# SwiGLU gate and up tiles as seven block products in place of eight on one Trainium2 core

### Which function is being tuned?

```python
def _swiglu(h, w_gate_up, w_down):
    gu = h @ w_gate_up
    return (jax.nn.silu(gu[..., :D_FF]) * gu[..., D_FF:]) @ w_down
...
        h = _rmsnorm(x, norm_ffn[l]) * (1.0 + sc_f) + sh_f
        x = x + gt_f * _swiglu(h, w_gate_up[l], w_down[l])
```

### What was edited?

In 38 of the 44 pairs (all but the first three of each layer) the silu and the up tile of a pair are taken as a 2 x 2 block matrix: A11, A12 are the silu tile's two slabs, A21, A22 the up tile's, and the tokens are 2 x 2 blocks by input half and token half. Strassen's algorithm in its form with 15 sums makes the four result blocks from seven products. A product is 4 blocks x 3 passes = 12 matmuls of 272 columns, so a pair has 84 matmuls where it had 96. Four weight sums (S1 to S4) are formed for each pair: S1, S2, S4 by DVE in PSUM banks of the mixer part, S3 by POOL in SBUF. ACT makes the high parts of all seven operands; DVE makes the low parts of the four sums and POOL those of the three plain slabs. Four token sums are formed once per layer by DVE and ACT, during the three plain pairs. The sums of products are finished by ACT copies and DVE additions. The slabs of every second pair land in a second set of four raw slots.

```diff
@@ -38,6 +38,7 @@
 SUMS_FILL = (2, 4, 6)
 ROOT_FILL = (7, 6, 5)
 GATE_TURN = 11
+PLAIN_PAIRS = (3, 0)
 P_CONV = 0
...
+    def seven(f, pairs):
+        at = [{} for _ in pairs]
+        parts = []
+        for q, i in enumerate(pairs):
+            parts.append({})
+            for slot, (name, source, first) in enumerate((("A21", 2 * i + 1, 0), ("A22", 2 * i + 1, SLOT_KT),
+                                                          ("A11", 2 * i, 0), ("A12", 2 * i, SLOT_KT))):
+                parts[q][name] = len(loads)
+                loads.append(((f"gu{f}", source), first, SLOT_KT, slot + (SLOTS if q % 2 != f else 0), []))
+        def group(q, kind):
+            at[q][kind] = len(groups)
+            groups.append((kind, parts[q].get(kind), SLOT_KT))
+            for name in {"S1": ("A21", "A22"), "S2": ("A11",), "S3": ("A11", "A21"), "S4": ("A12",)}.get(kind, (kind,)):
+                loads[parts[q][name]][4].append(len(groups) - 1)
+        group(0, "A11")
+        group(0, "S1")
+        for q in range(len(pairs)):
+            for kind in ("S2", "A12", "S3"):
+                group(q, kind)
+            if q + 1 < len(pairs):
+                group(q + 1, "A11")
+                group(q + 1, "S1")
+            group(q, "S4")
+            group(q, "A22")
+        x_side = 1 - side[0]
+        runs.append((list(pairs), at, parts, x_side, len(tiles)))
+        side[0] = (x_side + len(pairs) - 1) % 2
     pair(("rows", 0, ("first", 0)), ("conv", 0, ("first", 1)))
...
@@ -195,20 +237,40 @@
         add("branch2", i, ("branch2", i), H)
     block("out", "out", 0, KD)
     for f in range(2):
-        if f == 0:
-            pair(("silu0", 0, ("gu0", 0)), ("up0", 0, ("gu0", 1)))
-        for i in range(f == 0, KF):
-            add(f"silu{f}", i, (f"gu{f}", 2 * i), KD)
-            add(f"up{f}", i, (f"gu{f}", 2 * i + 1), KD)
+        for i in range(PLAIN_PAIRS[f]):
+            if i == 0:
+                pair((f"silu{f}", 0, (f"gu{f}", 0)), (f"up{f}", 0, (f"gu{f}", 1)))
+            else:
+                add(f"silu{f}", i, (f"gu{f}", 2 * i), KD)
+                add(f"up{f}", i, (f"gu{f}", 2 * i + 1), KD)
+        seven(f, range(PLAIN_PAIRS[f], KF))
         for i in range(KD):
             add(f"down{f}", i, (f"dn{f}", i), KF)
-    return tiles, slabs
-
-
-TILES, SLABS = stream()
+    return tiles, groups, loads, runs
+TILES, GROUPS, LOADS, RUNS = stream()
...
                 def load_slabs(upto):
-                    while at[0] < min(slab_base + upto, slab_end):
+                    while at[0] < min(load_base + upto, load_end):
                         n = at[0]
                         at[0] += 1
-                        sp.wait_ge(split_done, n - SLOTS + 1)
+                        if n - load_base == RUNS[0][2][1]["A21"]:
+                            sp.wait_ge(sig("t_ready"), SLOT_KT)
+                        if before[n] is not None:
+                            lb, prior = divmod(before[n], len(LOADS))
+                            for g in LOADS[prior][4]:
+                                g += lb * len(GROUPS)
+                                sp.wait_ge(ready[g % SLOTS], ready_at(g))
                         load_slab(sp, n)
...
@@ -772,10 +887,28 @@
             def _(pool):
                 for n in range(1, SLOTS if l == 0 else 0):
                     split_slab(pool, n)
+                seven_runs = {g + slab_base: (f, q, kind) for f, run in enumerate(RUNS)
+                              for q, at in enumerate(run[1]) for kind, g in at.items()}
                 for n in range(slab_base + SLOTS, slab_end):
+                    if n in seven_runs:
+                        f, q, kind = seven_runs[n]
+                        if kind[0] == "A":
+                            low_group(pool, n, raw_of(load_of(n)))
+                        if kind == "A11":
+                            parts, at = RUNS[f][2][q], RUNS[f][1]
+                            if q:
+                                prior = slab_base + at[q - 1]["S3"]
+                                pool.wait_ge(ready[prior % SLOTS], ready_at(prior))
+                            elif f == 0:
+                                pool.wait_ge(sig("t_ready"), SLOT_KT)
+                            for name in ("A11", "A21"):
+                                wait_landed(pool, load_base + parts[name])
+                            pool.tensor_tensor(S3, raw_of(load_base + parts["A11"]), raw_of(load_base + parts["A21"]),
+                                               ALU.subtract).then_inc(sig("s3_made"), 1)
+                        continue
                     split_slab(pool, n)
                     for i in range(8):
-                        if n == slab_base + last_slab(BASE["rope"] + i) + SLOTS:
+                        if n == slab_base + last_group(BASE["rope"] + i) + SLOTS:
...
+                def product(n, bank, tokens, fresh):
+                    n += slab_base
+                    pe.wait_ge(ready[n % SLOTS], ready_at(n))
+                    for j in range(SLOT_KT):
+                        for p, (a, b) in enumerate(((0, 0), (0, 1), (1, 0))):
+                            mm = pe.matmul(GP[:, bank, 0:HALF], whl[:, n % SLOTS, a, j * P:(j + 1) * P], tokens(b, j),
+                                           start=fresh and j == 0 and p == 0, stop=j == SLOT_KT - 1 and p == 2,
+                                           skip_group_check=True)
+                    mm.then_inc(slab_done, 1)
+                def seven_products(f):
+                    pairs, at, _, x_side, tile = RUNS[f]
+                    done = PAIR_START[f]
+                    def banks(q):
+                        return (0, 1, 2) if (x_side + q) % 2 == 0 else (3, 2, 1)
+                    def sum_of(s):
+                        return lambda b, j: HT[:, b, s, j, :]
+                    def block_of(half, first):
+                        return lambda b, j: HH[:, b, first + j, half * HALF:(half + 1) * HALF]
+                    def p1(q):
+                        if q:
+                            pe.wait_ge(sig("c21_done"), done + q - 1)
+                        if q < 2:
+                            side = x_side if q == 0 else 1 - x_side
+                            pe.wait_ge(buf_free[side], SIDE[:tile].count(side))
+                        product(at[q]["A11"], banks(q)[0], block_of(0, 0), True)
+                    def p5(q):
+                        if q:
+                            pe.wait_ge(sig("c11_done"), done + q)
+                        product(at[q]["S1"], banks(q)[1], sum_of(0), True)
+                    if f == 0:
+                        pe.wait_ge(sig("t_ready"), SLOT_KT)
+                    p1(0)
+                    p5(0)
+                    for q in range(len(pairs)):
+                        x, w, y = banks(q)
+                        pe.wait_ge(sig("p1_copied"), done + q + 1)
+                        product(at[q]["S2"], x, sum_of(1), False)
+                        if q:
+                            pe.wait_ge(sig("c12_done"), done + q)
+                        else:
+                            pe.wait_ge(buf_free[1 - x_side], SIDE[:tile].count(1 - x_side))
+                        product(at[q]["A12"], y, block_of(0, SLOT_KT), True)
+                        pe.wait_ge(sig("u1_copied"), done + q + 1)
+                        product(at[q]["S3"], x, sum_of(2), False)
+                        if q + 1 < len(pairs):
+                            p1(q + 1)
+                            p5(q + 1)
+                        pe.wait_ge(sig("p5_copied"), done + q + 1)
+                        product(at[q]["S4"], w, block_of(1, SLOT_KT), False)
+                        pe.wait_ge(sig("c22_done"), done + q + 1)
...
@@ -1266,8 +1468,9 @@
                     mm.then_inc(sig("ada_turned"), 1)
                 two_tiles()
                 drain(BASE["down0"])
-                drain(BASE["silu1"], sig("act_ready"), KF)
-                drain(BASE["down1"])
+                seven_products(0)
+                drain(BASE["down1"], sig("act_ready"), KF)
+                seven_products(1)
                 drain(len(TILES), sig("act_ready"), KF)
                 x_sums()
...
+                def token_sums(j):
+                    t = T_SUMS[j % 2]
+                    both = slice(j, j + SLOT_KT + 1, SLOT_KT)
+                    if j:
+                        dve.wait_ge(sig("t_value"), j)
+                    if j >= 2:
+                        dve.wait_ge(sig("t_ready"), j - 1)
+                    k.link(dve.tensor_tensor(brt[:, 24:26, :], HH[:, 0, both, :].bitcast(F32), HH[:, 1, both, :].bitcast(F32),
+                                             ALU.add))
+                    k.settle()
+                    k.link(dve.tensor_tensor(t[:, 0:4:2, :], H_PAIR[:, :, 1, :], H_PAIR[:, 0, :, :], ALU.subtract))
+                    k.settle()
+                    k.link(dve.tensor_tensor(t[:, 1, :], t[:, 2, :], H_PAIR[:, 0, 0, :], ALU.add))
+                    k.settle()
```

(250 more changed lines are left out.)

141 lines of the change are left out of this document (93 added, 48 removed).

### Where does the old version spend its time?

The page is one execution under the profiler, slowest core; times in us unless marked ns, Lnnn a source line. Parts: engine busy times, 40 slices in busy tenths (PEclk is TensorE's granted clock), DMA queues, the critical chain, the costliest instruction groups (busy, mean ns, idle before and its releaser), DMA issues. The chain is left out here.

```text
span 2649.2 us, 47857 instructions
## 1 busy us (share of the span) xinstructions
PE 2503.4 (94%) x20318; PEld 2394.6 (90%) x20318; DVE 1028.9 (39%) x1463; ACT 455.7 (17%) x856; POOL 1580.2 (60%) x1308
## 2 busy tenths in 40 slices
PE   6989999989999999999989899999899998999997
PEld 4879898979999999999978799889899897999997
DVE  4654414150843542222255634241427445222223
ACT  3422222121021110000034222311211212000001
POOL 2553334557456867777755442446565586777775
PEclk8989999999999999999989899999999999999999
DMA  8730113212423612322265210142241242223222
GB/s 333 250 96 29 33 45 103 78 60 88 116 65 104 241 65 88 87 91 88 86 227 183 71 36 29 48 120 72 64 140 49 61 153 67 89 85 92 89 84 78
DMA packets 167044, 263.93 MB, mean 100 GB/s; under 512 B 14128, under 2 KB 83376, under 8 KB 165040
## 3 DMA queue, kind: packets, MB, share of 16 engines
q1 hardware_dynamic: 166832, 260.88, 30.5%
HBM read 239.65 MB, written 21.17 MB: 98 GB/s over the span
## 5 line engine op out<-in xcount | busy, mean ns | idle before, releaser
L805 PE MATMUL gemm_psum<-h_hi_lo,w_hi_lo 128*128 128x272 f32 x12000 | 1624.0, 294 | 37.4 <-DVE h_hi_lo L1334 32.9
L805 PEld LDWEIGHTS gemm_psum<-h_hi_lo,w_hi_lo 128*128 128x128 f32 x12000 | 1556.0, 192 | 82.6 <-issue 78.6
L527 POOL TENSOR_TENSOR w_hi_lo<-w_raw,consts 128x512 fp32r<-128x512 f32 (+1 forms) x644 | 694.9, 1079 | 992.9 <-PE gemm_psum L805 928.2
L529 POOL TENSOR_TENSOR w_hi_lo<-w_raw,w_hi_lo 128x512 fp32r<-128x512 f32 (+1 forms) x644 | 860.1, 1335 | 50.4
L1987 ACT ACTIVATE tiles<-gemm_psum 128x544 f32<-128x544 f32 (+1 forms) x188 | 116.3, 623 | 1199.2 <-PE gemm_psum L805 1198.7
L805 PE MATMUL gemm_psum<-ffn_hi_lo,w_hi_lo 128*128 128x272 f32 x2112 | 264.8, 287 | 0.0
L805 PEld LDWEIGHTS gemm_psum<-ffn_hi_lo,w_hi_lo 128*128 128x128 f32 x2112 | 264.4, 188 | 0.0
L1969 DVE TENSOR_TENSOR tiles<-gemm_psum,tiles 128x544 f32<-128x544 f32 x44 | 31.9, 725 | 384.1 <-PE gemm_psum L805 376.2
L805 PE MATMUL gemm_psum<-o_hi_lo,w_hi_lo 128*128 128x272 f32 x1152 | 154.0, 290 | 0.0
L805 PEld LDWEIGHTS gemm_psum<-o_hi_lo,w_hi_lo 128*128 128x128 f32 x1152 | 147.0, 189 | 0.0
L1987 ACT ACTIVATE scratch<-mix_psum 128x512 f32<-128x512 f32 (+3 forms) x112 | 58.7, 547 | 335.1 <-PE mix_psum L1082 156.1
(11 more groups left out here) (234 smaller groups left out, 1919.5 us busy)
## 6 DMA issues: line engine op xcount, KB each, us to landing
w_raw<-in_w_gu SPq DMA_DIRECT2D x176, 256.0 KB, 2.7
tiles<-in_w_ada SPq DMA_DIRECT2D x64, 512.0 KB, 4.5
w_raw<-in_w_merge SPq DMA_DIRECT2D x96, 256.0 KB, 2.6
w_raw<-in_w_first SPq DMA_DIRECT2D x68, 256.0 KB, 4.9
w_raw<-in_w_ret SPq DMA_DIRECT2D x64, 256.0 KB, 2.7
w_raw<-in_w_hg SPq DMA_DIRECT2D x64, 256.0 KB, 2.7
w_raw<-in_w_dn SPq DMA_DIRECT2D x64, 256.0 KB, 2.6
w_raw<-in_w_merge SPq DMA_DIRECT2D x96, 128.0 KB, 2.1
```

The source lines that it names most:

```text
L527: pool.tensor_tensor(hi, src, ones[:, 0:1].broadcast_to([P, words]), ALU.mult).then_inc(hi_done, 1)
L529: pool.tensor_tensor(lo, src, hi.bitcast(F32), ALU.subtract).then_inc(split_done, 1)
L805: mm = pe.matmul(GP[:, 2 * (tile % 2) + h, 0:HALF], whl[:, n % SLOTS, a, j * P:(j + 1) * P], rhs[:, b, step, h * HALF:(h + 1) * HALF], sta ...
```

### How long did it take before?

| what | value |
|---|---|
| time, median of 3 runs | 2650.67 us (2650.28 to 2653.68) |
| span of the profiled execution | 2649.2 us |
| TensorE matmul busy | 2503.4 us, 94% of the span |
| POOL busy | 1580.2 us, 60% |
| DVE busy | 1028.9 us, 39% |
| ACT busy | 455.7 us, 17% |
| HBM read | 239.65 MB |

### What happened to the run time?

New time over old: 0.985, so faster.

The changed kernel takes 2611.32 us (median of 4 runs, 2609.29 to 2614.02) against 2651.1 us before (2650.28 to 2653.68). The ratio is 0.985 with a 95% interval of 0.9836 to 0.9864, so it is faster by about 40 us. The prediction said 2612 us.

What follows compares the result with a forecast made beforehand. The prediction took TensorE to bound the feed-forward part: about 46 us gained in the pairs less 8 us given back makes 38 us, so 2612 us, range 2597 to 2640 (faster 0.89, same 0.03, slower 0.08).

Steps and rivals of the forecast that it cites:

- TensorE bounds the part: Feed-forward part: TensorE is busy for all 40 us of a stretch with 321 matmuls and waits for nothing.
- The ceiling: Feed-forward pairs: 11.96 us falls to 10.47 us; 38 pairs x 1.49 us = 57 us is the most removable.
- The pair's new length: Pairs with 84 matmuls: about 10.6 to 10.8 us each, a gain of about 46 us.
- some 10 us of DVE work a pair: New pairs: DVE's PSUM and SBUF operations add up to some 10 us, an estimate, against TensorE's 10.47.
- DVE's waits in order: New pairs: with these waits, DVE's work was expected to give a pair of about 10.6 to 10.8 us.
- the operations that read and write only SBUF: DVE in a new pair: about four such operations, 1.0 to 1.2 us each with POOL half busy.
- The give-back at the starts: Token sums hold TensorE up perhaps 3 us a layer; fill and end of four runs about 0.5 us each.
- The strongest other way: DVE's SBUF operations stay at 1.70 us, waits chain to ACT: pair 12.2 us, kernel about 2668 us; slower overall 0.08.

### Why the prediction came out right, and where two of its terms did not

**The main cause.** The kernel is 40 us faster because TensorE sets the pace of a pair both before and after, and a pair has 84 matmuls in place of 96: 12.03 us became 10.56 us in 38 pairs, 56 us. About 15 us of that are lost where the new products start, once in each of the two layers. Both were shown by runs. With the seventh product of each pair taken twice (96 matmuls again, all new sums kept) a pair took 12.07 us and the kernel 2667.33 us against 2651.98 before the change. With the token sums formed for one of four blocks of channels the kernel took 2595.2 us, 57 us under the kernel before.

**That TensorE bounds the part** was right. It was read from a stretch of 40 us with 40 us of matmuls and no wait; the changed kernel shows the same in its steady pairs (40.00 of 40 us, from 1020 to 1060 us). The ceiling was put at 57 us by dividing 40 us by the 321 matmuls of a window, 124.6 ns each. The starts of whole runs give 125.3 ns before the change and 125.7 ns in the new products. The 456 matmuls taken away are worth 57 us, and the 84 that stay in each of 38 pairs take about 1 us more, which leaves 56 us.

**The pair's new length was expected at 10.6 to 10.8 us, a gain of 46 us; it was 10.56 us and the gain 56 us.** This is the first mis-sized term. The prediction added up some 10 us of DVE work a pair and charged TensorE 0.1 to 0.3 us a pair for DVE's waits in order. In the steady pairs TensorE waited for nothing, and DVE's work was 7.3 us. Most of the difference is in the operations that read and write only SBUF, which were put at about four of 1.0 to 1.2 us. There are three in a pair, and one of them has only 272 columns (four pairs, 1020 to 1060 us: count, busy, mean ns, idle before):

```profile
L2258 DVE TENSOR_TENSOR ffn_hi_lo<-tiles,ffn_hi_lo 128x544 fp32r<-128x544 f32 x4 | 2.9, 714 | 0.0
L625 DVE TENSOR_TENSOR w_hi_lo<-sample_cols,w_hi_lo 128x512 fp32r<-128x512 f32 x4 | 2.8, 694 | 0.9 <-ACT w_hi_lo L2327 0.9
...
L2251 DVE TENSOR_TENSOR tiles<-tiles 128x272 f32<-128x272 f32 x4 | 1.7, 431 | 0.0
```

They take 1.8 us a pair in place of 4.0 to 4.8. So part of the error is the count, and part the price, which was set between 0.73 and 1.70 us by POOL's share of busy time. A share does not say this; the order in time does. The rows below are of the changed kernel in order of time (start, length), first in the plain pairs, where POOL is full, then from 1010 us on in the steady pairs. DVE:

```profile
951.77 1.69 DVE L2177 TENSOR_TENSOR ffn_hi_lo<-tiles,ffn_hi_lo 128x544 fp32r<-128x544 f32 x1
...
970.18 0.72 DVE L2177 TENSOR_TENSOR ffn_hi_lo<-tiles,ffn_hi_lo 128x544 fp32r<-128x544 f32 x1
...
1013.29 0.71 DVE L2258 TENSOR_TENSOR ffn_hi_lo<-tiles,ffn_hi_lo 128x544 fp32r<-128x544 f32 x1
...
1017.00 0.69 DVE L2221 TENSOR_TENSOR mix_psum<-w_raw 128x512 f32<-128x512 f32 x1
```

POOL:

```profile
951.39 1.48 POOL L625 TENSOR_TENSOR w_hi_lo<-w_raw,w_hi_lo 128x512 fp32r<-128x512 f32 x1
...
1010.96 1.28 POOL L625 TENSOR_TENSOR w_hi_lo<-w_raw,w_hi_lo 128x512 fp32r<-128x512 f32 x1 [1.43 <-ACT w_hi_lo L2327]
1014.27 1.30 POOL L625 TENSOR_TENSOR w_hi_lo<-tiles,w_hi_lo 128x512 fp32r<-128x512 f32 x1 [2.02 <-ACT w_hi_lo L2327]
1017.00 1.83 POOL L625 TENSOR_TENSOR w_hi_lo<-w_raw,w_hi_lo 128x512 fp32r<-128x512 f32 x1 [1.43 <-ACT w_hi_lo L2327]
```

At 951.39 POOL begins first and ends at 952.87. DVE, begun at 951.77, ends at 953.46, 0.6 us after it: it took 1.69 us where the same operation takes 0.72 at 970.18 with POOL idle (no row of POOL from 966.84 to 975.87 us). At 1013.29 DVE falls into POOL's gap of 2.02 us. At 1017.00 both begin together; DVE keeps its 0.69 us and POOL takes 1.83 in place of 1.28 (this operation of DVE reads two slabs from SBUF and writes to PSUM). The pairs run in step with TensorE, so DVE's operations fall into the same places of POOL's order in every pair, and there they mostly met an idle POOL or went ahead of it: DVE's low part of the result (line 2258) took 715 ns in the median of 38. With the high parts of three slabs a pair put back on POOL its median was 1296 ns, which shows that POOL's work sets the price; that the order in time does it is read from the rows above. The Trainium skill says this in "SBUF — State Buffer", section "Who interferes with whom": a DVE instruction with two SBUF inputs contends with a GpSimd instruction that reads SBUF, and the one that issues first blocks the other. By these rows the trace agrees.

**DVE's load was also thought to matter more than it does.** With the high parts of the three plain slabs made by POOL again, DVE was busy 36 of 40 us, 9.5 us a pair and close to the 10 us of the prediction. TensorE was still busy all 40, the pair stayed at 10.56 us, and the kernel took 2615.06 us. So the charge for DVE's waits was wrong in itself, and not only because DVE's work was put too high. With eleven of the seventh product's twelve matmuls left out, the pair fell to 9.18 us. At 10.56 us a pair nothing but TensorE binds.

**The give-back at the starts was expected at 3 us a layer plus 0.5 us a run, 8 us in all; it was about 15.** This is the second mis-sized term. The mechanism was named rightly: the token sums' work on DVE holds TensorE up. Their size was right too (estimated 30 us; in the first layer the five lines of them were busy 27 us). Two things were missed.

The first is where the waits come. In the three plain pairs DVE forms token sums in front of its product of the silu and the up tile. ACT makes the high parts of these sums, for which it waits for DVE, in front of its copy of the next silu tile. That product and that copy free TensorE's PSUM buffers. TensorE so waits not only at the end (2.69 us in the first layer, 2.39 in the second) but also inside the plain pairs (0.60 us behind ACT and 1.73 behind DVE in the first layer, 1.98 behind ACT in the second). These waits are 9.4 us. For the first two, ACT and then DVE, until TensorE goes on at 961.68 and at 969.66 us:

```profile
959.91 1.11 ACT L2327 ACTIVATE h_sums_hi_lo<-tiles 128x1088 fp32r<-128x1088 f32 x1 [8.34 <-DVE tiles L2195]
960.93 0.60 ACT L2327 ACTIVATE tiles<-gemm_psum 128x544 f32<-128x544 f32 x1
...
967.54 1.28 DVE L2200 TENSOR_TENSOR h_sums_hi_lo<-tiles,h_sums_hi_lo 128x1088 fp32r<-128x1088 f32 x1
968.74 0.72 DVE L2171 TENSOR_TENSOR tiles<-gemm_psum,tiles 128x544 f32<-128x544 f32 x1
```

The second is the granted clock, for which the prediction had no term. In the first layer it was 0.78 from 975 to 980 us, in which TensorE was busy for 2.31 of 5 us, and 0.54 from 980 to 985 us, nearly all at the lower of its two levels (1.2 and 2.4 GHz). The first 36 matmuls of the first layer's products took 985.92 - 978.61 = 7.31 us where they take 4.53 at full clock, 2.8 us more. In the second layer 96 matmuls of a plain pair took 1.5 us more. Waits and clock together make 13.7 of the 15 us; the rest was not traced. With three quarters of the token sums left out, the waits and the slow stretches were gone, and so were the 15 us.

**The strongest other way**, all of DVE's SBUF operations at 1.70 us and a pair of 12.2 us, did not come, neither in the changed kernel (10.56 us) nor with POOL loaded at least as heavily as before the change (busy 34.6 of 40 us against 31.0; 10.56 us). Its condition was met only in part there: DVE's operations with both inputs in SBUF took 1.0 to 1.8 us on the mean, by line. What a pair takes with all of them at 1.70 us was not measured, and the prediction's own terms for that case add up to 12.5 us, not 12.2.

**The two errors cancelled.** 46 - 8 = 38 us was expected and 56 - 15 = 41 us is what the parts give, against 40 measured. The time was right to 1 us, but its two terms were off by 10 and by 7 us. The mechanism was right; that the number was this close is luck.

### What carries over to other kernels?

Where TensorE is busy without a wait, fewer matmuls are worth their full time as long as the other engines' work for one period fits into that period; add their work up by engine, and if it fits, look for a wait of TensorE in a run before charging it for one. Here there was none with DVE busy for 9.5 of 10.56 us. Look for the loss at the ends of the steady run: preparation done by an engine that also frees buffers delays those first, and here TensorE came back at a lower granted clock behind two of the five added waits. In these traces, how long a DVE operation on two SBUF inputs takes is read from whether a POOL operation is in flight when it begins, not from POOL's share of busy time.

### What was not expected of the hardware?

In the loop over the pairs, DVE's busy time rose by 31% (27.5 to 36.0 us in 40) with no operation added to it, when POOL made the high parts of three slabs a pair again; POOL's own sum S3 took 1.74 us there in place of 1.29. And the granted clock does not follow from the length of a wait alone. Behind a wait of TensorE of 1.98 us, in the second layer, it was 0.82 from 2241 to 2246 us and 0.84 from 2246 to 2251, and the 96 matmuls behind the wait show 13.79 us where 12.27 is usual. The next wait, 2.39 us, was longer, and the rows from 2256 to 2261 and from 2261 to 2266 us show 1.00. The waits of 0.60 and 1.73 us in the first layer left it at 1.00 (both rows show 6.25 us for 48 matmuls). What decides was not tested.
